# A hybrid decoder layer on one core: adaptive matrix loaded by rows, two units by column halves, final norm regrouped

**Profiler page.** How to read it: one execution, slowest core, us unless ns; L and a number is a source line. 1 busy time by engine, 2 the same in 40 slices (tenths; PEclk the granted TensorE clock), 3 DMA queues, 4 the chain that set the end, 5 groups by cost and what they waited for, 6 DMA issues and landing times.

```text
span 2514.5 us, 40943 instructions
## 1 busy us (share of the span) xinstructions
PE 2319.5 (92%) x10592; PEld 1750.8 (70%) x10593; DVE 1444.8 (57%) x2234; ACT 1310.9 (52%) x2077; POOL 501.6 (20%) x488
## 2 busy tenths in 40 slices
PE   3999999999999999989888699999999999999992
PEld 3777888997777767864464376777777777776771
DVE  6667311115555551352446377687787787877775
ACT  5158311115666663101411366677777777776773
POOL 1000000000000000100000044344444444444441
PEclk7999999999999999999969899999999999999996
DMA  6111122210111114482131289978799899899996
GB/s 254 49 51 42 51 76 76 68 34 26 51 42 34 43 54 181 176 284 88 61 137 42 92 290 330 375 200 262 230 312 323 270 286 344 272 312 362 289 294 185
DMA packets 176234, 436.67 MB, mean 174 GB/s; under 512 B 11761, under 2 KB 99978, under 8 KB 159514
## 3 DMA queue, kind: packets, MB, share of 16 engines
q1 hardware_dynamic: 133690, 269.03, 29.1%
q0 software_dynamic: 42256, 166.51, 23.3%
q10 hardware_dynamic: 208, 0.07, 0.0%
HBM read 356.63 MB, written 79.46 MB: 173 GB/s over the span
## 4 chain that ended last, share of the span: by engine, by line
PE 69%; DMA 12%; issue 5%; DVE 5%; ACTq 3%; ACT 3%; DVEq 1%; SPq 0%; POOL 0%; POOLq 0%
PE PS L755 16%; PE PS L756 15%; PE PS L757 15%; DMA W<-in_w_e_dram 5%; DMA moe_sum_dram<-yo,sidx 5%; PE PS L962 4%; PE PS L1106 3%; PE PS L866 3%; PE PS L916 3%; PE PS L1013 2%; PE PS L1079 2%; ACTq L520 2%; PE PS L894 1%; ACTq L516 1%; PE PS L1020 1%
## 5 line engine op out<-in xcount | busy, mean ns | idle before, releaser
L1742 DVE TENSOR_TENSOR W13l<-W,W13h 128x1024 fp32r<-128x1024 f32 x408 | 486.9, 1219 | 67.5 <-ACT W13h L1406 66.3
L1406 ACT ACTIVATE W13h<-W 128x1024 fp32r x408 | 419.1, 1054 | 49.2 <-DMA W<-in_w_e_dram 43.0
L755 PE MATMUL PS<-W13h,xTh 128*128 128x512 f32 x808 | 328.0, 406 | 45.7 <-DVE xTl L1742 44.4
L755 PE MATMUL PS<-hH,Wh 128*128 128x512 f32 x768 | 318.3, 415 | 4.8 <-DVE hL L1543 4.5
L757 PE MATMUL PS<-W13h,xTl 128*128 128x512 f32 x808 | 319.6, 395 | 0.0
L756 PE MATMUL PS<-W13l,xTh 128*128 128x512 f32 x808 | 318.4, 394 | 0.0
L757 PE MATMUL PS<-hH,Wl 128*128 128x512 f32 x768 | 302.1, 393 | 0.0
L756 PE MATMUL PS<-hL,Wh 128*128 128x512 f32 x768 | 301.8, 393 | 0.0
L720 POOL DMA_INDIRECT moe_sum_dram<-yo,sidx x101 | 184.6, 1828 | 165.0 <-DMA moe_sum_dram<-yo,sidx 67.3
L1517 DVE TENSOR_TENSOR Wl<-Wraw,Wh 128x1024 fp32r<-128x1024 f32 x64 | 78.1, 1222 | 241.3 <-ACT Wh L1150 241.0
L755 PEld LDWEIGHTS PS<-W13h,xTh 128*128 128x128 f32 x808 | 154.1, 191 | 85.5 <-issue 56.6
(11 more groups left out here) (319 smaller groups left out, 4103.7 us busy)
## 6 DMA issues: line engine op xcount, KB each, us to landing
W<-in_w_e_dram SPq DMA_DIRECT2D x192, 1024.0 KB, 9.8
Wraw<-in_w_in_dram SPq DMA_DIRECT2D x56, 512.0 KB, 3.6
AW<-in_w_ada_dram POOLq DMA_DIRECT2D x12, 2048.0 KB, 13.4
XS<-in_x_dram SPq DMA_DIRECT2D x4, 1024.0 KB, 8.2
Wraw<-in_w_proj_rnn_dram SPq DMA_DIRECT2D x8, 512.0 KB, 3.7
gated_dram<-gateT POOLq DMA_DIRECT2D x8, 512.0 KB, 3.5
heads_hi_dram<-oTh POOLq DMA_DIRECT2D x8, 512.0 KB, 2.9
heads_lo_dram<-oTl POOLq DMA_DIRECT2D x8, 512.0 KB, 3.5
```

What stands on the lines that cost most here:

```text
L755: pe.matmul(dst, lh, rh, start=first, stop=False)
L1406: act.activation(W13h[:, b, :, 2 * c:2 * c + 2, :], W13[:, ds(par, 1), :, 2 * c:2 * c + 2, :].rearrange("p o w k n -> p (o w) k n"), ACT.C ...
L1742: dve.tensor_tensor(out_, whole, exact.bitcast(fp32), ALU.subtract).then_inc(s, 1)
```

**Timings so far.**

| what | value |
|---|---|
| time, median of 3 runs | 2522.88 us (2521.34 to 2532.7) |
| profiled execution, its own time | 2516.12 us |
| its span | 2514.5 us |
| PE busy | 2319.5 us (92%) |
| DVE busy | 1444.8 us (57%) |
| ACT busy | 1310.9 us (52%) |
| POOL busy | 501.6 us (20%) |
| DMA moved | 436.67 MB, mean 174 GB/s |
| mean granted clock of TensorE | 0.962 of full speed |

**Computes.**

```python
cond = silu(c)
mod = cond @ w_ada + b_ada                # w_ada is (1024, 6144); sh1, sc1, gt1, sh2, sc2, gt2 = split(mod, 6)
h = rms_norm(x, g_pre_mix) * (1 + sc1) + sh1
y = hybrid_mixer(h, ...)                  # h @ w_in, then RG-LRU and differential attention, merged
x = x + gt1 * rms_norm(y, g_post_mix)
h = rms_norm(x, g_pre_ffn) * (1 + sc2) + sh2
y = moe_ffn(h, ...)                       # 64 experts, 8 for each token, and a shared one
x = x + gt2 * rms_norm(y, g_post_ffn)     # the output; 1024 tokens of 1024, fp32
```

**Patch.** The first 2,048 columns of w_ada are loaded in eight blocks of 128 rows (rows of 8 KB) by SyncE right behind the tokens, ahead of the tiles of w_in. VectorE sums each block of rows over all 2,048 columns in one operation, between the pairs of tokens that it normalises, and the last block in two halves. The small vectors are split: eight loads on ScalarE's queue are waited for at the start, and cond is made ahead of the squares; the other eight are issued behind the second tile of w_in. Both low(0) and low(1) stand ahead of mod. h is made first for tokens 0 to 511 (all k), then for the rest, and TensorE does the first half of units 0 and 1, then their second halves. At the end the product with ROWS moves ahead of the root: into a buffer FG, for tiles 0 to 4 on VectorE and for tiles 5, 6, 7 on GpSimd; one operation, `FG * rstd + Y`, is left for each tile. The table of the root is loaded ahead of the squares. The filler rows of h2d wait for the first sums.

```diff
--- before.py
+++ after.py
@@ -54,7 +54,7 @@
         xnT = at("xnT", 64, [P, KT, T])
         xcT = at("xcT", 64, [P, KT, T])
         XS = at("XS", 96, [P, TT, D])
-        AW = at("AW", 0, [P, 4, KT, HALF])
+        AW = at("AW", 0, [P, KT, 4 * HALF])
         AA = at("AA", 128, [P, 4, HALF])
         xpad = at("xpad", 144, [P, 2, 4 + T])
...
         FS = at("FS", 0, [P, TT, D])
+        FG = at("FG", 32, [P, TT, D])
+        BY_POOL = (5, 6, 7)
         vr0 = at("vr0", TMP + 44, [P, P])
-        vr1 = at("vr1", TMP + 44.5, [3 * KT + 1, P])
+        vr1 = at("vr1", 140, [3 * KT + 1, P])
         CON = 192
         ident = at("ident", CON, [P, P])
...
+        s_ada2_loaded = [sem(f"s_adb{j}") for j in range(2)]
         s_raw = [sem(f"s_raw{j}") for j in range(4)]
         s_hi = sem("s_hi")
...
 
-        N_SMALL = 12 + 4
+        N_ROWS, N_LATER = 8, 4 + 4
         s_turn = {e: sem(f"s_turn_{e.name}") for e in (nc.sync.engine, nc.scalar.engine, nc.vector.engine,
                                                         nc.tensor.engine, nc.gpsimd.engine)}
...
             x_tiles(XS)
-            for dst, r0, src in vector_rows():
-                if dst is vr1:
-                    sp.dma_start(dst[r0:r0 + src.shape[0], :], src).then_inc(s_vectors_loaded, 16)
-            for j, n in enumerate(("lam_q1", "lam_k1", "lam_q2", "lam_k2")):
-                sp.dma_start(lqk[:, j * HD:(j + 1) * HD], a[n]).then_inc(s_vectors_loaded, 16)
+            for k in range(KT):
+                sp.dma_start(AW[:, k, :], a["w_ada"][0][k * P:(k + 1) * P, 0:4 * HALF]).then_inc(s_ada_loaded[k], 16)
+
+            def later_vectors():
+                for dst, r0, src in vector_rows():
+                    if dst is vr1:
+                        sp.dma_start(dst[r0:r0 + src.shape[0], :], src).then_inc(s_later_loaded, 16)
+                for j, n in enumerate(("lam_q1", "lam_k1", "lam_q2", "lam_k2")):
+                    sp.dma_start(lqk[:, j * HD:(j + 1) * HD], a[n]).then_inc(s_later_loaded, 16)
 
...
                 sp.dma_start(Wraw[:, t % 4, :, :], wtile(W, ds(c, P))).then_inc(s_raw[t % 4], 16)
+                if t == 1:
+                    later_vectors()
                 if 4 <= t < 8:
                     gate_weights(t - 4)
...
                 sp.wait_ge(s_out_ready, t + 1)
-                sp.dma_start(out[0, t * P:(t + 1) * P, :], FS[:, t, :]).then_inc(s_out_stored, 16)
+                sp.dma_start(out[0, t * P:(t + 1) * P, :], FG[:, t, :]).then_inc(s_out_stored, 16)
             sp.wait_ge(s_out_stored, 16 * TT)
             for b in range(2):
...
 
-            pool.wait_ge(s_vectors_loaded, 16 * N_SMALL)
-            for c in range(4):
-                ada(c, AW[:, c, :, :]).then_inc(s_ada_loaded[c], 16)
-
+            pool.wait_ge(s_ada_summed, 4)
             for b in range(2):
                 pool.dma_start(h2d[T + HD * b:T + HD * (b + 1), 0:D], a["x"][0, HD * b:HD * (b + 1), :])\
...
                     pool.wait_ge(s_ada_summed, c - 1)
-                ada(c, AW2[:, c % 2, :, :]).then_inc(s_ada_loaded[c % 2], 16)
+                ada(c, AW2[:, c % 2, :, :]).then_inc(s_ada2_loaded[c % 2], 16)
             with pool.Fori(0, TT // 2) as i:
                 for b in range(2):
...
 
+            for t in BY_POOL:
+                pool.wait_ge(s_sum_loaded[t // 2], 32)
+                pool.tensor_tensor(FG[:, t, :], FS[:, t, :], ROWS[:, 3, :], ALU.mult).then_inc(s_scaled, 1)
+
         def split(dst, lh, ll, rh, rl, first, last):
 
...
             pe.wait_ge(s_const_ready, 1)
-            pe.wait_ge(s_vectors_loaded, 16 * N_SMALL)
-            pe.transpose(PS[:, 4, 0:P], vr0[:, :], ident[:, :])
-            pe.transpose(PS[:, 5, 0:3 * KT + 1], vr1[:, :], ident[0:3 * KT + 1, 0:3 * KT + 1])\
-                .then_inc(s_vectors_turned, 1)
+            pe.wait_ge(s_vectors_loaded, 16 * N_ROWS)
+            pe.transpose(PS[:, 4, 0:P], vr0[:, :], ident[:, :]).then_inc(s_vectors_turned, 1)
 
             def ada_sums(chunks, parts):
 
...
             ada_sums(range(4), AA)
+            pe.wait_ge(s_later_loaded, 16 * N_LATER)
+            pe.transpose(PS[:, 5, 0:3 * KT + 1], vr1[:, :], ident[0:3 * KT + 1, 0:3 * KT + 1])\
+                .then_inc(s_vectors_turned, 1)
+
+            def unit_half(pos, r, mh, ml, half, turned=None):
+
+                p = pos % 2
+                n = slice(half * HALF, (half + 1) * HALF)
+                for k in range(KT):
+                    if turned is not None:
+                        pe.wait_ge(s_h_ready, turned + k + 1)
+                    last = split(PS[:, 2 * p + half, :], Wh[:, r % 2, k, :], Wl[:, r % 2, k, :],
+                                 mh[:, k, n], ml[:, k, n], k == 0, k == KT - 1)
+                return last
 
             def unit(pos, r, mh, ml):
 
-                p = pos % 2
                 pe.wait_ge(s_lo, tile_of(r) + 1)
                 if pos >= 2:
-                    pe.wait_ge(s_pair[p], pos // 2)
+                    pe.wait_ge(s_pair[pos % 2], pos // 2)
                 for half in range(2):
-                    n = slice(half * HALF, (half + 1) * HALF)
-                    for k in range(KT):
-                        if pos == 0 and half == 0:
-                            pe.wait_ge(s_h_ready, k + 1)
-                        last = split(PS[:, 2 * p + half, :], Wh[:, r % 2, k, :], Wl[:, r % 2, k, :],
-                                     mh[:, k, n], ml[:, k, n], k == 0, k == KT - 1)
+                    last = unit_half(pos, r, mh, ml, half)
                 last.then_inc(s_unit, 1)
 
             def gates(n):
@@ -818,7 +836,13 @@
                                          xcT[:, n, half * HALF:(half + 1) * HALF], start=True, stop=True)
                 last.then_inc(s_gates_mul, 1)
 
-            for n in range(KT):
+            pe.wait_ge(s_lo, 2)
+            for half in range(2):
+                for n in range(2):
+                    last = unit_half(n, n, hH, hL, half, KT * half if n == 0 else None)
+                    if half:
+                        last.then_inc(s_unit, 1)
+            for n in range(2, KT):
                 unit(n, n, hH, hL)
             pe.wait_ge(s_lam_ready, 1)
             pe.wait_ge(s_x_copied, TT)
...
             act.wait_ge(s_act_input, 1)
+            step(act.activation(junkf[:, 0:1], eps[:, 0:1], ACT.Silu))
+            act.wait_ge(s_vectors_turned, 1)
+            act.activation(vc0[:, :], PS[:, 4, 0:P], ACT.Copy).then_inc(s_columns_ready, 1)
+            act.wait_ge(s_columns_ready, 1)
+            act.activation(cond[:, :], ccol[:, :], ACT.Silu).then_inc(s_columns_ready, 1)
             for q in range(TT // 2):
                 act.wait_ge(s_x_loaded[q], 16)
                 rms_of(XS, q, None, junkf)
-            act.wait_ge(s_vectors_turned, 1)
-            act.activation(vc0[:, :], PS[:, 4, 0:P], ACT.Copy).then_inc(s_columns_ready, 1)
-            act.activation(vc1[:, :], PS[:, 5, 0:3 * KT + 1], ACT.Copy).then_inc(s_columns_ready, 1)
-            act.wait_ge(s_columns_ready, 1)
-            act.activation(cond[:, :], ccol[:, :], ACT.Silu).then_inc(s_columns_ready, 1)
             for t in range(TT):
                 act.wait_ge(s_x_turned, t + 1)
                 act.activation(xnT[:, :, t * P:(t + 1) * P], pair3(t % 2), ACT.Copy).then_inc(s_x_copied, 1)
@@ -1166,9 +1190,13 @@
                 exact(r)
             act.wait_ge(s_mod1_ready, 2)
             act.wait_ge(s_x_copied, TT)
-            for k in range(KT):
-                act.activation(hH[:, k, :], xnT[:, k, :], ACT.Identity, scale=a1[:, k:k + 1], bias=mod[:, k:k + 1])\
-                    .then_inc(s_h_exact, 1)
+            for half in range(2):
+                n = slice(half * HALF, (half + 1) * HALF)
+                for k in range(KT):
+                    act.activation(hH[:, k, n], xnT[:, k, n], ACT.Identity, scale=a1[:, k:k + 1], bias=mod[:, k:k + 1])\
+                        .then_inc(s_h_exact, 1)
+            act.wait_ge(s_vectors_turned, 2)
+            act.activation(vc1[:, :], PS[:, 5, 0:3 * KT + 1], ACT.Copy).then_inc(s_columns_ready, 1)
             act.wait_ge(s_act_input, 2)
             act.activation(spt[:, 0:KT], spt[:, KT:2 * KT], ACT.Exp).then_inc(s_exps_done, 1)
             act.wait_ge(s_act_input, 4)
...
             outputs(2 * np1 + 2, 0, 32 * np1 + 48)
+            step(act.activation(junk[:, 0:1], eps[:, 0:1], ACT.Sqrt))
             for t in range(TT):
                 act.wait_ge(s_sum_loaded[t // 2], 32)
                 step(act.activation(junk[:, :], FS[:, t, :], ACT.Square, accum_out=ss[:, t:t + 1]))
...
 
-            for q in range(TT // 2):
+            def normed(q):
+
                 dve.wait_ge(s_rms, q + 1)
                 link(dve.reciprocal(rstd[:, 2 * q:2 * q + 2], rms[:, 2 * q:2 * q + 2]))
                 for t in (2 * q, 2 * q + 1):
                     dve.tensor_scalar(XS[:, t, :], XS[:, t, :], rstd[:, t:t + 1], None, ALU.mult)\
                         .then_inc(s_x_normed, 1)
+
```

(83 more changed lines are left out.)

**After the run.** Run time stayed within half a per cent, down by 0.41%.

The changed kernel took 2513.22 us (median of 6 runs, 2511.64 to 2516.26) beside 2523.15 us for the kernel before (6 runs, 2516.35 to 2532.7): ratio 0.9959, 95% interval 0.9939 to 0.9979, or 0.41% faster. Measured again later, 12 runs against 23, it was 2516.09 beside 2519.62 us, ratio 0.9988 (0.9974 to 1.0001). The span of the profiled execution is 2512.1 us, before 2514.5.

The account below looks back on a forecast made before the run. TensorE was taken to run back to back between the ends, VectorE to limit the start's sums and pace the end. Gains of 10 + 7.5 = 17.5 us off 2522.9 gave 2505.5 us, range 2498 to 2513.

Parts of the forecast that it names:

- the two terms of the sum: Gains forecast at the kernel's two ends: 10 us at the start and 7.5 us at the end, together 17.5 us.
- mod at 42.5 us: Start: VectorE's sums end near 39 us, two units' lows follow, then mod at 42.5, 10.4 us earlier than before.
- the strongest way to no gain: Start: small vectors land as late as 15 us, sums slip to 45, stores bind the end: about 2517 us.
- 2.4 us per sum: Start: each VectorE sum of 2,048 elements takes about 2.4 us, estimated from 9.36 us for fourteen of 512.
- TensorE meets a new wait ahead of unit 2: Start: VectorE reaches unit 2's low part about 76 us; TensorE waits about 5 us, unit 2 begins 11 us earlier.
- 1 us for the granted clock: Start: 1 us taken off the gain because the granted clock may fall in the wait ahead of unit 2.
- Halves let unit 0 run faster and unit 1 fill in: Start: unit 0 at about 1.05 us per half step, whole step 1.86; both units end near 71, not 87.1.
- The end gains 7.5 us: End: VectorE keeps one operation of 1.28 us per tile, the last ending near 2503.5 us; gain 7.5 us.
- 1 us back for transfers: End: stores of 0.5 MB want 1.3 us each, so transfers may take back 1 us of the gain.

**Why the prediction had the structure right and both sizes wrong.**

**Main cause of the outcome.** Both ends gave less than half of what was forecast. At the start the adaptive sums came 6.1 us earlier and not 10.4, and VectorE's program order then held TensorE idle for 6.6 us ahead of the third of eight units, unit 2, whose first part ran at half the clock. At the end the three products given to GpSimd stretched three operations of VectorE from 1.3 to 3.4 us. In the rows of its traces the change gives about 6 us, 0.24%: 4.0 us at the start and 2.0 to 2.6 us at the end (the last of the eight units of the first stage copied out at 148.4 and 148.5 us instead of 152.4; the last stage 31.0 and 31.7 us long instead of 33.65). Two measurements of the time relative to the kernel before, 0.9959 (0.9939 to 0.9979) and 0.9988 (0.9974 to 1.0001), lie on both sides of 0.9976, and both intervals hold it. The first median is 9.9 us lower, the second 3.5 us. The stage of the experts, which the change does not touch, varies by as much as these two differ: it took between 1051.1 and 1058.1 us in eight traces, and 1054.3 and 1058.1 us in two traces of one and the same kernel. The forecast was 17.5 us and 2505.5 us, range 2498 to 2513, with a chance of 0.80 for more than 0.5% and 0.18 for what came, less than 0.5%. The first median, 2513.22 us, lies at the upper bound, and that it came so near is luck in part: the second ratio, taken off the 2522.9 us from which the forecast counted, gives 2519.9 us, well outside. The order of the work was foreseen, the two terms of the sum were 10 us for 4.0 and 7.5 us for about 2.

**"mod at 42.5 us": 46.86.** At the start this step missed most, 4.4 of 6.0 us. VectorE's sums were put at 39 us and ended at 40.98. ScalarE now awaits the small vectors ahead of its squares and began them at 10.22 us instead of 7.22, by the rows the likely source of the 2 us; no run tests it alone. (The vectors landed by 9.3 us, far from the 15 us that the forecast named as the strongest way to no gain.) The forecast's 2.4 us per sum is also not what its source gives: 9.36 us for fourteen operations of 512 is 2.67 us for 2,048 elements; measured were 2.47 us. The larger miss lies behind the sums. A sum over whole rows has none of its columns complete until the last row is in, so TensorE's 32 one-column matmuls could start only at 39.84 us, in the middle of VectorE's last block, and took 6.98 us at a granted clock of 0.50. By blocks of columns, half of them had run beside VectorE's second chain (at 38.95 us), and 3.0 us were left from VectorE's last sum (49.95) to mod (52.95); now it is 5.9 us. This is read from the rows of both kernels; no run changed it alone. The small operations that make the low parts of units 0 and 1 (1.2 us each), which the forecast counted as the delay, ran inside these 7 us and cost nothing.

**"TensorE meets a new wait ahead of unit 2": it does.** The forecast had the wait at 5 us and the gain at the start of unit 2 at 11; they were 6.6 and 6.5. Unit 2 began 4.6 us later than forecast (80.59 instead of 76), nearly all of it from the 4.4 us of mod. That VectorE's order (sixteen half steps, the softplus chain, the first convolution, then the low part of unit 2) holds unit 2 was shown by moving the chain behind the second convolution and each low part ahead of the convolution: the wait vanished and the last unit was copied out at 139.2 us instead of 148.4. Which of the two moves was needed was not separated.

**"1 us for the granted clock": 2.5.** In the idle 6.6 us the granted clock fell from 1.00 to 0.50, and it was back at 1.00 by 85.5 us, with unit 2 running since 80.59; unit 2 took 13.4 us instead of 10.88. With the wait gone, in the run with the chain and the low parts moved, the clock stayed at 1.00. This step down to 1.2 GHz and back is described in the Trainium skill, "TensorE: Matmul & The Clock Gate", section "HAM oscillation — how this bites in real kernels": idle gaps between bursts of matmuls send the clock down, and the next burst starts slow. The trace agrees, with 6.6 us idle and 0.50 behind them.

**"Halves let unit 0 run faster and unit 1 fill in": true, and no gain.** The forecast drew 0.6 us from them at unit 2 (11 us earlier there against 10.4 at mod). Units 0 and 1 did end 7.6 us earlier by halves than by whole steps (73.98 against 81.63), but sixteen steps of about 1.06 us keep VectorE longer than eight of 1.86 us, and the low part of unit 2 came 2.1 us later for it (79.31 against 77.25). So unit 2 began only 1.0 us earlier than with whole steps, behind an idle TensorE, and lost 2.5 us to the clock. Without the halves the last unit was copied out at 146.9 us, with them at 148.4: they cost 1.5 us. So all of the start's gain comes from the earlier mod: 6.1 us there, 5.5 us kept without the halves, 4.0 with them.

**"The end gains 7.5 us": 1.3 to 2.6.** That is the range of five traces with the new end (31.0 to 32.4 us instead of 33.65). The forecast's own terms, VectorE done at 2503.5 instead of 2511.4 us and 1 us back for transfers, give 6.9 to 7.9. It took three products off VectorE and put their price for VectorE at nothing. While GpSimd multiplied (8.92 us for the three), three operations of VectorE took 3.3 to 3.4 us instead of 1.22 to 1.28: 6.3 us lost (6.67 + 3.36 instead of 2.48 + 1.22) to save three of 1.22. With all eight products on VectorE no operation was longer than 1.285 us and the stage was 1.8 us shorter still (29.2 against 31.0), though it had the same loads and stores, so the transfers are not the cause. The Trainium skill, "SBUF — State Buffer", section "Who interferes with whom", has the rule: a VectorE instruction with two inputs in SBUF and a GpSimd instruction that reads SBUF exclude each other for a whole instruction. The trace agrees: a stretched operation lasts its own 1.28 us and 2.1 us more, as if it stood behind one of GpSimd's each time, and GpSimd's second and third product take 3.1 and 3.3 us where the first took 2.35. Transfers were to take back 1 us and took none: from VectorE's last operation to the end it was 3.1 us both before and after.

**What stays open.** In the times the parts are hardly seen: the new start alone measured 0.9995 (0.9982 to 1.0007), the new end alone 1.0005 (0.9996 to 1.0015), an interval that excludes the 1.8 us that its own trace shows in the last stage. In the traces of both, the experts began later than the start accounts for: from the copy of the last unit to them it was 1260.3 and 1259.5 us, against 1255.9 in the kernel before and 1256.4 to 1257.6 in the five others. With the new start alone its 4.0 us were gone by then (1408.6 us against 1408.3). Up to the last score product of the attention, near 934 us, the start's shift was still whole. What makes this stretch and the stage of the experts vary, and whether the edits have any bearing on them, was not found. So the 6 us are what the rows show at the two ends. The times of the whole change agree with them, and that of the new end alone does not.

**What to carry to other kernels.**

When a stage is moved forward, look for the first wait behind it that another engine's program order sets: here moving a chain of small operations of nearly 10 us behind, and the low parts ahead, was worth more (9.2 us in the rows) than the whole change. Split a reduction so that its last step on another engine can run beside it; whole rows left it for the end here (5.9 us instead of 3.0). And handing three of eight products to GpSimd was no help where VectorE worked on two SBUF inputs at the same time: the stage was 1.8 to 3.1 us slower in the traces than with VectorE alone, while the times cannot tell the two apart (ratios 0.9959 and 0.9988 against 0.9972).

**What the runs showed of the hardware.**

- VectorE beside GpSimd, both on 128x1024 fp32 with two inputs in SBUF: 3.3 to 3.4 us instead of 1.22 to 1.28, in five traces of four kernels; GpSimd's own product took 2.35 to 3.3 us.
- TensorE's granted clock fell from 1.00 to 0.50 within an idle stretch of 6.6 us; the unit behind it took 13.4 us instead of 10.88.
- 32 fp32 matmuls with one moving column at a granted clock of 0.50 took 6.98 us, 0.22 us each: their weight loads were busy for 6.90 us of it.
- Tokens and matrix, 12.6 MB on one queue, came at 400 to 445 GB/s in the first trace of the changed kernel. In its second the matrix came at 328 to 393 GB/s, and VectorE's sums still ran without a wait (mod at 47.07 instead of 46.86 us).
